# Second-block projections in whole fp32 products, S5 spread over four units, and squares taken as the input lands

**Trace summary.** The page is one execution under the profiler, slowest core; times in us unless marked ns, Lnnn a source line. Parts: engine busy times, 40 slices in busy tenths (PEclk is TensorE's granted clock), DMA queues, the critical chain, the costliest instruction groups (busy, mean ns, idle before and its releaser), DMA issues.

```text
span 3633.3 us, 51581 instructions
## 1 busy us (share of the span) xinstructions
PE 3376.0 (93%) x21172; PEld 3008.4 (83%) x21172; DVE 2308.7 (64%) x3139; ACT 1617.0 (45%) x2087; POOL 208.8 (6%) x125
## 2 busy tenths in 40 slices
PE   6998878999999988877887999999999999999997
PEld 6997777888888878766776988888888888888886
DVE  4563537655565456788744779987645566666664
ACT  3553435665444444222343344444445444444443
POOL 0000100000000002344300000000000000000000
PEclk9997999999999999989999999999999999999999
DMA  5553124666555554443323456667677777777663
GB/s 165 155 178 105 65 93 137 221 220 214 186 186 185 179 150 148 147 132 130 129 77 111 152 188 210 195 222 231 232 236 235 250 234 233 234 239 233 229 200 132
DMA packets 216003, 653.42 MB, mean 180 GB/s; under 512 B 37398, under 2 KB 56503, under 8 KB 213559
## 3 DMA queue, kind: packets, MB, share of 16 engines
q1 hardware_dynamic: 196864, 627.79, 53.1%
q10 hardware_dynamic: 18904, 22.34, 1.8%
HBM read 605.80 MB, written 44.24 MB: 179 GB/s over the span
## 4 chain that ended last, share of the span: by engine, by line
PE 47%; DVE 4%; ACT 1%; issue 0%; DVEq 0%; ACTq 0%
PE psum L494 47%; DVE w_lo L1040 1%; ACT w_hi L1893 0%; DVE mixers L1539 0%; DVE routing L1757 0%; DVE mixers L1403 0%; DVE routing L1403 0%; DVE routing L1765 0%; DVE xs L1073 0%; DVE h L1686 0%; DVE x L1062 0%; DVE h L1874 0%; ACT sq L1906 0%; PE psum L498 0%; ACT xs L2334 0%
## 5 line engine op out<-in xcount | busy, mean ns | idle before, releaser
L494 PE MATMUL psum<-x,w_hi 128*128 128x256 f32 (+2 forms) x8256 | 2236.7, 344 | 75.1 <-DVE x L1062 38.1
L1040 DVE TENSOR_TENSOR w_lo<-raw,w_hi 128x1024 fp32r<-128x1024 f32 x1050 | 1308.6, 1248 | 1117.0 <-ACT w_hi L1893 1115.2
L1893 ACT ACTIVATE w_hi<-raw 128x1024 fp32r<-128x1024 f32 x1050 | 1110.3, 1058 | 1615.0 <-PE psum L494 1587.0
L494 PE MATMUL psum<-x,w_lo 128*128 128x256 f32 x6176 | 1746.9, 283 | 0.0
L494 PEld LDWEIGHTS psum<-x,w_hi 128*128 128x128 f32 (+1 forms) x8256 | 1439.1, 193 | 284.7 <-issue 59.0
L494 PEld LDWEIGHTS psum<-x,w_lo 128*128 128x128 f32 x6176 | 1184.3, 192 | 0.6
L494 PE MATMUL psum<-expert_hidden,w_hi 128*128 128x512 f32 x1024 | 361.9, 397 | 0.0
L494 PE MATMUL psum<-mlp_hidden,w_hi 128*128 128x512 f32 x1024 | 360.1, 396 | 0.0
L494 PE MATMUL psum<-expert_hidden,w_lo 128*128 128x256 f32 x1024 | 288.2, 281 | 0.0
L494 PE MATMUL psum<-mlp_hidden,w_lo 128*128 128x256 f32 x1024 | 287.5, 281 | 0.0
L494 PEld LDWEIGHTS psum<-expert_hidden,w_hi 128*128 128x128 f32 x1024 | 192.2, 188 | 47.5
(11 more groups left out here) (291 smaller groups left out, 2127.4 us busy)
## 6 DMA issues: line engine op xcount, KB each, us to landing
raw<-in_mlp_w SPq DMA_DIRECT2D x256, 512.0 KB, 3.6
raw<-in_peer_u SPq DMA_DIRECT2D x256, 512.0 KB, 4.3
raw<-in_peer_v SPq DMA_DIRECT2D x256, 512.0 KB, 4.1
raw<-in_w_in SPq DMA_DIRECT2D x128, 512.0 KB, 3.6
raw<-in_w_out SPq DMA_DIRECT2D x64, 512.0 KB, 3.5
raw<-in_ple_gate SPq DMA_DIRECT2D x32, 512.0 KB, 4.3
raw<-in_wq SPq DMA_DIRECT2D x32, 512.0 KB, 3.5
scratch_gelu<-expert_gelu SPq DMA_DIRECT2D x64, 256.0 KB, 2.3
```

The costliest lines, as they stand in the source:

```text
L494: return t.matmul(o, l, r, start=start, stop=stop)
L1040: v.tensor_tensor(lo, raw[:, m % SLOTS, 0:units[m][1]], hi.bitcast(F32), ALU.subtract).then_inc(*up(lo_made))
L1893: a.activation(halves_of(m)[0], raw[:, m % SLOTS, 0:units[m][1]], ACT.Copy).then_inc(*up(hi_made))
```

**Starting point.**

- time, median of 3 runs: 3629.93 us (3625.66 to 3632.83)
- the profiled execution: 3635.42 us, its span 3633.3 us
- TensorE busy: 3376.0 us (93%)
- VectorE busy: 2308.7 us (64%)
- ScalarE busy: 1617.0 us (45%)
- GpSimd busy: 208.8 us (6%)
- mean granted TensorE clock: 0.969
- from 1600 to 1700 us: TensorE, VectorE, GpSimd busy: 75.07, 80.71, 42.67 us
- granted clock and DMA rate there: 0.88, 127 GB/s

**Computes.**

```python
def rmsnorm(x, g):
    xf = x.astype(jnp.float32)
    y = xf * lax.rsqrt(jnp.mean(xf * xf, axis=-1, keepdims=True) + RMS_EPS)
    return (y * g.astype(jnp.float32)).astype(x.dtype)

# second_block: W = 1024, N_IN = 4 * W + 8 + 1024
xn = rmsnorm(h, norm1_g[l])
z = xn @ w_in[l]
q, k, v, o, gates, u = jnp.split(z, [W, 2 * W, 3 * W, 4 * W, 4 * W + 2 * H], axis=-1)
qk = jax.nn.silu(causal_dwconv(jnp.concatenate([q, k], axis=-1), conv_qk_w[l]))
...
hm = mlstm_chunkwise(to_heads(q), to_heads(k), to_heads(v), li, lf)
...
ys = s5_groups(u, ...)      # per group of 16 channels: a complex scan over 256 tokens, 64 states
mix = jnp.concatenate([hm, ys], axis=-1).astype(h.dtype) @ w_out[l]
h = h + mix.astype(h.dtype)
h = h + peer(rmsnorm(h, norm2_g[l]), ...)
```

**Modification.** All units of the second block's `w_in2` and `w_v2` are planned without a split (80 units). TensorE waits for the load itself and multiplies the raw fp32 weights with unsplit fp32 activations, `x_whole`, which the norm now keeps in the first quarter of the mixers' buffer; the S5 buffers that were there move to `xs` and `half`. x2, the split activations, is still made for the gate product. S5's round of a pair of state tiles is laid over four units in new places on TensorE and VectorE, its two scans are apart, and the tables are loaded three units earlier. The convolution steps stand one every four units. At the start the squares come before the splits, the first unit is split after the norm's root and the second half way through the norm's high and low parts, and the seven small loads move from ScalarE's queue to SyncE's, behind the first four weight units.

```diff
@@ -244,17 +244,17 @@
             by, count = of
             return (gemm_act if by == "act" else gemm_dve), count
 
-        def plan_pair(srcs, by, ring=THREE, halves=None):
+        def plan_pair(srcs, by, ring=THREE, halves=None, whole_units=()):
             parts = []
             for blocks in srcs:
                 part = []
                 for c in halves or range(2 * len(blocks)):
-                    part.append((plan(blocks[c // 2][:, (c % 2) * HALF:(c % 2 + 1) * HALF]), 8 * c))
+                    part.append((plan(blocks[c // 2][:, (c % 2) * HALF:(c % 2 + 1) * HALF], split=c not in whole_units), 8 * c))
                 parts.append(part)
             return group(parts, by, ring)
 
-        def plan_tokens(src, by):
-            part = [(plan(src[:, c * HALF:(c + 1) * HALF]), 4 * c) for c in range(4)]
+        def plan_tokens(src, by, whole_units=()):
+            part = [(plan(src[:, c * HALF:(c + 1) * HALF], split=c not in whole_units), 4 * c) for c in range(4)]
             return [group([part], by) for _ in range(TT)]
 
         def pairs_of(w, first, n, by, **more):
@@ -280,14 +280,16 @@
         g_emb = [group([], "act") for _ in range(8)]
         g_sig = pairs_of(A["ple_gate"], 0, KT, "act")
 
-        g_u2 = pairs_of(A["w_in2"], 32, 8, "act")
+
+        WHOLE, WHOLE_TOKENS = (0, 1), (0, 1, 2, 3)
+        g_u2 = pairs_of(A["w_in2"], 32, 8, "act", whole_units=WHOLE)
         g_qk2, g_v2, g_o2 = [], [], []
         for p in range(8):
-            g_qk2 += pairs_of(A["w_in2"], 2 * p, 2, "act")
+            g_qk2 += pairs_of(A["w_in2"], 2 * p, 2, "act", whole_units=WHOLE)
             if p < 4:
-                g_v2.append(plan_tokens(A["w_v2"][p], "act"))
+                g_v2.append(plan_tokens(A["w_v2"][p], "act", WHOLE_TOKENS))
             else:
-                g_o2 += pairs_of(A["w_in2"], 24 + 2 * (p - 4), 2, "act")
+                g_o2 += pairs_of(A["w_in2"], 24 + 2 * (p - 4), 2, "act", whole_units=WHOLE)
         n_gates2 = plan(A["w_gates2"], KT * 8)
         g_out2_1 = pairs_of(A["w_out2"], 0, KT, "dve", halves=[1])
         g_out2_0 = pairs_of(A["w_out2"], 0, KT, "dve", halves=[0])
@@ -422,10 +424,10 @@
         c_tmp = [cut(mix2, temp2 + 1024 * i, ST, 32) for i in range(3)]
         c_re, c_im = c_w[:, 0], c_w[:, 1]
         hold = [mix2[:, temp2 + 512 * i:temp2 + 512 * i + 512] for i in range(9)]
-        spare = [mix2[:, 512 * i:512 * i + 512] for i in range(4)]
+        x_whole = cut(mix2, 0, KT, SEQ)
         trig = [(hold[2 * i], hold[2 * i + 1]) for i in range(TRIGS)]
-        state = [(hold[6], hold[7]), (spare[0], spare[1])]
-        turned_re = [spare[2], spare[3]]
+        state = [(hold[6], hold[7]), (xs[:, 0, :], xs[:, 1, :])]
+        turned_re = [half[:, 0, :], half[:, 1, :]]
         t1, t2 = hold[8], work[:, 1024:1536]
         PAIRS = ST // 2
         magic = 1.5 * 2.0 ** 23
@@ -546,11 +548,18 @@
                         if n == g.units[0]:
                             for past in g.before:
                                 t.wait_ge(*evicted_by(past))
-                        t.wait_ge(*lo_ready[n])
-                        hi, lo = (w.rearrange("p (k f) -> p k f", k=8) for w in halves_of(n))
+                        if units[n][2]:
+                            t.wait_ge(*lo_ready[n])
+                            hi, lo = (w.rearrange("p (k f) -> p k f", k=8) for w in halves_of(n))
+                        else:
+                            t.wait_ge(slot_in[n % SLOTS], 16 * (n // SLOTS + 1))
+                            w = raw[:, n % SLOTS, :].rearrange("p (k f) -> p k f", k=8)
                         for k in range(k0, k0 + 8):
                             if x_at is not None and j == 0 and k % 2 == 0:
                                 t.wait_ge(al_made, x_at + k // 2 + 1)
+                            if not units[n][2]:
+                                made = mm(o, w[:, k - k0, :], x_whole[:, k, :], k == k_first, k == k_end - 1)
+                                continue
                             mm(o, hi[:, k - k0, :], x[:, k, 0, :], k == k_first, False)
                             mm(o, hi[:, k - k0, :], x[:, k, 1, :], False, False)
                             made = mm(o, lo[:, k - k0, :], x[:, k, 0, :], False, k == k_end - 1)
...
-                    hi, lo = (w.rearrange("p (k f) -> p k f", k=4) for w in halves_of(n))
+                    if units[n][2]:
+                        t.wait_ge(*lo_ready[n])
+                        hi, lo = (w.rearrange("p (k f) -> p k f", k=4) for w in halves_of(n))
+                    else:
+                        t.wait_ge(slot_in[n % SLOTS], 16 * (n // SLOTS + 1))
+                        w = raw[:, n % SLOTS, :].rearrange("p (k f) -> p k f", k=4)
                     for tile, g in enumerate(pair_):
...
+                            if not units[n][2]:
+                                made = mm(o, x_whole[:, k, tok], w[:, k - k0, :], k == 0, k == KT - 1)
+                                continue
                             mm(o, x[:, k, 0, tok], hi[:, k - k0, :], k == 0, False)
                             mm(o, x[:, k, 0, tok], lo[:, k - k0, :], False, False)
                             made = mm(o, x[:, k, 1, tok], hi[:, k - k0, :], False, k == KT - 1)
@@ -825,26 +841,31 @@
 
             def s5():
 
-                for p in range(PAIRS + 3):
-                    if p < PAIRS:
-                        if p == 0:
-                            t.wait_ge(params2_in, params2_total)
-                        else:
-                            t.wait_ge(s5_bu_taken, p)
-                        if p % 4 == 0:
-                            t.wait_ge(*evicted(g_u2[p // 4]))
-                        for j in range(2):
-                            i = 2 * p + j
-                            a, f = 32 * (i % 4), i // 4
-                            for c in range(2):
-                                made = mm(psum[:, 3 + j, c * SEQ:(c + 1) * SEQ], b_w[a:a + 32, f, c, :],
-                                          u2[a:a + 32, f, :], True, True)
-                        made.then_inc(s5_bu, 1)
-                    yield
-                    if 2 <= p < PAIRS + 2:
+                def inputs(p):
+                    if p == 0:
+                        t.wait_ge(params2_in, params2_total)
+                    else:
+                        t.wait_ge(s5_bu_taken, p)
+                    if p % 4 == 0:
+                        t.wait_ge(*evicted(g_u2[p // 4]))
+                    for j in range(2):
+                        i = 2 * p + j
+                        a, f = 32 * (i % 4), i // 4
+                        for c in range(2):
+                            made = mm(psum[:, 3 + j, c * SEQ:(c + 1) * SEQ], b_w[a:a + 32, f, c, :],
+                                      u2[a:a + 32, f, :], True, True)
+                    made.then_inc(s5_bu, 1)
+
+                inputs(0)
+                yield
+                for p in range(PAIRS + 2):
+                    if p >= 2:
                         s5_out(p - 2)
                     yield
                     yield
+                    yield
+                    if p + 1 < PAIRS:
+                        inputs(p + 1)
                     yield
 
             beside = s5()
@@ -1502,42 +1528,50 @@
 
 
...
-            scaled_split(h, x2, "norm1", KT)
+            scaled_split(h, x2, "norm1", KT, keep=x_whole)
 
             def s5():
 
-                for p in range(PAIRS + 3):
-                    if p >= 3 and (p - 3) % 2:
...
+                yield
+                for p in range(PAIRS + 2):
+                    now = p < PAIRS
+                    sn, cs = trig[p % TRIGS]
+                    zr, zi = state[p % 2]
+                    br, bi = bu_ps[:, :, 0, :], bu_ps[:, :, 1, :]
+
+                    def scan(j):
+                        v.wait_ge(*mine.now)
+                        s = slice(j * SEQ, (j + 1) * SEQ)
+                        m = mag[:, 2 * p + j:2 * p + j + 1].broadcast_to([P, SEQ])
+                        for z in (zr, zi):
+                            made = v.tensor_tensor_scan(z[:, s], m, z[:, s], 0.0, ALU.mult, ALU.add)
+                        made.then_inc(*up(s5_scanned))
+
+                    if now:
                         v.wait_ge(trig_loaded[p % TRIGS], 16 * (p // TRIGS + 1))
                         v.wait_ge(s5_bu, p + 1)
-                        if p >= 2:
-                            v.wait_ge(s5_read_out, p - 1)
                         v.wait_ge(*mine.now)
                         v.tensor_tensor(two(t1), two(cs), br, ALU.mult).then_inc(*up(s5_begun))
                         v.tensor_tensor(two(t2), two(sn), bi, ALU.mult).then_inc(*up())
+                        if p >= 2:
+                            v.wait_ge(s5_read_out, p - 1)
                         product(zr, t1, t2, ALU.add).then_inc(*up())
+                    yield
+                    if now:
                         product(two(t1), two(cs), bi).then_inc(*up())
```

(96 more changed lines are left out.)

**Forecast.** TensorE's work was taken to bound the projections' stage once waits went: 308 + 44 + 6 + 5 = 363 us, about 11 less. With 13 saved at the start, 3630 - 11 - 13 = 3606 us, range 3590 to 3624.

**Effect.** Change in run time: -1.7%.

| | before | after |
|---|---|---|
| time, median | 3631.38 us (4 runs, 3625.66 to 3633.2) | 3567.26 us (4 runs, 3563.06 to 3576.64) |
| ratio of the times, 95% interval | | 0.983 (0.9806 to 0.9853) |
| span of the profiled execution | 3633.3 us | 3574.8 us |
| TensorE busy | 3376.0 us (93%) | 3401.7 us (95%) |
| VectorE busy | 2308.7 us (64%) | 2176.6 us (61%) |

The account below looks back on a forecast made before the run.

Parts of the forecast that it names:

- The waits should nearly all go.: Second block's projections: TensorE's 72 us idle before S5's products, and the slower clock that follows, should nearly all vanish.
- The price of an fp32 product, 0.481 us: Second block's projections: each whole fp32 product, two records, takes TensorE 0.481 us; 640 of them give 308 us.
- S5's products, 44 us: Second block's projections: S5's products keep TensorE busy for 25.7 + 18.2 = 44 us of the stage.
- 11 us for the head and for waits left: Second block's projections: 6 us for the first, x-paced products and slow clock there, plus 5 us of waits left.
- The start, 13 us: Kernel's start: squaring input pieces as they land brings the first product forward, saving 13 us.
- The way to the other side: Projections: held raw slots, then late loads, rotation or states stall TensorE 2 us per round; kernel 3638 us; slower: 0.06.

**Why the prediction was right in its direction and wrong in its size.**

**The main cause.** Of the 64 us, 11.5 are the start: with the start's changes alone the kernel took 3620.0 us where the kernel before took 3631.5. The other 53 are waits of TensorE, and slow products after them, that went away in the second block's projections: that stage fell from 373.7 to 320.2 us, though a whole fp32 unit costs TensorE 3.55 us and a split one 2.89. Of the 373.7 us, TensorE's products need 231 and S5's 33, so 110 were waits and slow clock; of the 320.2 some 4 are. These 106 less the 52 that the whole products cost more are the 54 gained. Before, TensorE waited in every round of four units for VectorE or GpSimd. The first line is the 100 us from 1600 of the kernel before (busy times of TensorE, its weight loads, VectorE, ScalarE and GpSimd, then the granted clock, the DMA share and GB/s), the others are a stretch in it:

```profile
1600.00:1700.00 100.00, 75.07 (x529) 66.40 (x528) 80.71 (x83) 23.25 (x29) 42.67 (x27) 0.88 0.39 127
```
```profile
1644.10 4.43 DVE L1539 TENSOR_TENSOR_SCAN mixers<-work,mixers 128x256 f32<-128x256 f32 x4
...
1648.45 1.20 DVE L1040 TENSOR_TENSOR w_lo<-raw,w_hi 128x1024 fp32r<-128x1024 f32 x1
1649.57 0.47 DVE L1513 SCALAR_TENSOR_TENSOR mixers<-mixers,cols,psum 128x256 f32<-128x256 f32 x1
...
1650.19 1.93 PE L494 MATMUL psum<-mixers 128*32 128x256 f32 x8 [5.60 <-DVE mixers L1513]
...
1656.66 1.06 ACT L1893 ACTIVATE w_hi<-raw 128x1024 fp32r<-128x1024 f32 x1 [10.91 <-PE psum L494]
1657.75 1.23 DVE L1040 TENSOR_TENSOR w_lo<-raw,w_hi 128x1024 fp32r<-128x1024 f32 x1 [5.14 <-ACT w_hi L1893]
```

TensorE may write S5's outputs only when VectorE has added the ones before to u2 (line 1513). That addition of 0.47 us stands in VectorE's queue behind four scans and a low part. TensorE idles for 5.60 us. Meanwhile it frees no split slot, so ScalarE idles for 10.91 us before the next high part, and VectorE, which owes that low part, idles for 5.14 us. The engines wait in a ring: none was full (TensorE busy 75 and VectorE 81 of the 100 us), and from 1500 us on rounds took 17.3 to 23.2 us where TensorE had 13.6 of work (96 split records of 0.120 us and 2.07 for S5). The addition falls into every second round, and long rounds of 22.7 to 23.2 us alternate with short ones of 17.3 to 18.8. With nothing but this addition moved two units earlier the kernel took 3604.5 us instead of 3630.8.

**"The waits should nearly all go."** Right. The idle time before S5's products fell from 72 to 0.8 us, and the granted clock from 1600 to 1700 us rose from 0.88 to 1.00. But the reason was given as two things together, VectorE's relief and the wider spread of S5's steps, and either does most of it alone. With whole units and the old steps (and the new start) the stage was 320.2 us, the same as after, and the kernel took 3567.1 against 3567.3 us. With the new steps and all units split the stage was 330.5 us and the kernel took 3578.2. So the new steps bring 41.5 us where units are split and nothing where they are whole: the gains of the two parts overlap and can't be added.

**The price of an fp32 product, 0.481 us, was the step that failed most.** The forecast gave TensorE 640 of them, 308 us, in this stage. The price was read from the squares' sums of the norm, 32 records in 7.70 us. In the projections 64 records took 14.21 us, 0.444 us a product. The sums are not free-running. These are TensorE's weight loads (PEld) and ScalarE's squares in just the stretch of the kernel before from which the price was read:

```profile
1423.32 0.63 ACT L1906 ACTIVATE sq<-h 128x512 f32<-128x512 f32 x1 [0.82 <-PE psum L494]
1424.00 1.59 PEld L494 LDWEIGHTS psum<-sq,const 128*128 128x128 f32 x8 [0.32 <-ACT sq L1906]
1424.18 0.63 ACT L1906 ACTIVATE sq<-h 128x512 f32<-128x512 f32 x1 [0.23 <-PE psum L494]
1425.23 0.63 ACT L1906 ACTIVATE sq<-h 128x512 f32<-128x512 f32 x1 [0.42 <-PE psum L494]
1425.91 1.59 PEld L494 LDWEIGHTS psum<-sq,const 128*128 128x128 f32 x8 [0.32 <-ACT sq L1906]
```

ScalarE waits for TensorE to have summed an earlier square, and TensorE's weight loads wait 0.32 us for the next square before every eight records. So eight records come 1.91 us apart, 0.239 a record. Within a group of eight they start 0.216 us apart, and only around the change to the next group 0.295 and 0.320: the price took the waits in. A free-running product costs 0.432 us by these same rows. The page "TensorE: Matmul & The Clock Gate" of the Trainium skill, section "Wait — 56ns, not 53.3ns?", gives N / 2.4 GHz + about 2.5 ns from start to start at the full clock; if a record stands for two passes of 256 columns, an estimate from it is 0.218 us a record and 0.437 a product. The measured 0.444 agrees within 2%, the 0.481 does not. For an fp32r record of 256 columns, taken as one pass, the same formula would be 0.109 us where the rows show 0.120, so the agreement is no proof of the two passes. The 640 products cost 64 x 3.55 + 16 x 3.50 = 283 us, not 308, with 3.55 us a unit from these 14.21 us of four units, and 3.50 from 14.01 us where no S5 output stands between them. That is 25 of the 43 us by which the stage was set too long (363 against 320.2).

**S5's products, 44 us, were mis-sized.** The term was a sum of busy times, in which neighbours overlap and which held slow products after waits: the eight output records lasted 1.93 us after a wait of 5.6, and take 1.00 in a round of the kernel after; the eight input records take 1.07. In place they take 16 x (1.07 + 1.00) = 33 us. Another 11 us.

**11 us for the head and for waits left.** What remains of 320.2 after 283 and 33 is 4 us. Another 7.

**The start, 13 us.** Right within 2: 11.5 measured. The first product came 13.5 us sooner, at 27.0 us. But the second weight unit is now split between the halves of the norm's output: before the 25th product TensorE waits 1.86 us for VectorE's next low part of x, which stands behind the low part of that unit, and 11.8 us are left. At the 49th product 10.9 are left (40.2 against 51.1 us), and so it stays. These 24 products ran from 46.6 to 51.1 us before, at the full granted clock, and from 34.7 to 40.2 us after, at a mean of 0.69; how much of the last 0.9 us is the clock and how much the split was not tried.

**The way to the other side.** It was that whole units hold their slots until they are multiplied and that loads, GpSimd's rotation or S5's states then stall TensorE. Nothing of it came: loads, rotation and states were always in time, with 160 GB/s in the middle of the stage against 127 before.

**What the change left.** Whole units turned a stage bound by the ring of waits into one bound by TensorE: a round is 16.28 us of TensorE without a pause, with VectorE 61% busy. That is the other side of the same price. With every second unit split TensorE's round falls to 15.09 us and VectorE is 92% busy; the kernel took 3546.9 us, 20 less than with all units whole.

**What to carry to other kernels.**

Where two engines share the work of a stage, first ask whether either is full: if both show gaps, look for a short instruction that stands late in an in-order queue and closes a ring, as the addition of 0.47 us did here; moving it was worth 26 us. Two cures of one wait don't add up, so test each alone; and if a cure moves work from one engine to another, move only as much as fills both. Take the price of an instruction from a stretch in which nothing waits, in records per time, and not from a busy sum or from a stretch that hands buffers to and fro.

**What the runs showed of the hardware that was not expected.**

A pause of TensorE costs more than its length. After the 5.60 us of waiting above, S5's eight output records lasted 1.93 us, and the next 13 records of split units were 0.21 us apart instead of 0.12: some 2 us more, an estimate from these rows. From 1648.5 to 1655 us the granted clock was 0.50, that is 1.2 of the 2.4 GHz, and full before and after. The same eight records lasted 1.93 us in ten of the 16 rounds, with the clock at 0.50, and 1.06 in the other six, with the clock full; the ten include all seven that follow a wait for VectorE's addition. In the 100 us from 1600, the granted clock, which is the mean over these two levels, was 0.88 in the kernel before, 0.93 with the new steps alone, and 1.00 with all units whole.

VectorE's scans have no fixed duration, but two. In the projections' stage every scan beside which the trace has no GpSimd instruction took 0.66 to 0.69 us, and every other 1.57 to 1.69, with none between: 47 and 17 of the 64 scans of the kernel after, and 19 and 45 with whole units and the old steps. A mean hides this. In the groups by line from 1450 to 1720 us the scans of the kernel after, and then those with whole units and the old steps, read:

```profile
L1547 DVE TENSOR_TENSOR_SCAN xs<-work,xs 128x256 f32<-128x256 f32 x32 | 29.9, 974 | 0.6
L1547 DVE TENSOR_TENSOR_SCAN mixers<-work,mixers 128x256 f32<-128x256 f32 x32 | 27.0, 885 | 0.6
```
```profile
L1560 DVE TENSOR_TENSOR_SCAN xs<-work,xs 128x256 f32<-128x256 f32 x32 | 43.5, 1418 | 0.3
L1560 DVE TENSOR_TENSOR_SCAN mixers<-work,mixers 128x256 f32<-128x256 f32 x31 | 39.9, 1346 | 0.2
```

The work is the same and the means are 0.89 to 0.97 and 1.35 to 1.42 us, by how many of the scans fall beside GpSimd's rotation. The page "SBUF — State Buffer" of the Trainium skill, section "SBUF: two separate sides", says that a VectorE instruction with two SBUF inputs and a GpSimd instruction that reads SBUF lock each other out of a shared port pair. The rows agree in direction; no run here separates the port from other causes. In the kernel after it cost nothing, as VectorE was not the bound.
